# A weight chunk of 512 KB in one transfer, or in two of 256 KB

### What does this kernel compute?

```python
h = h + hybrid_mixer(rms_norm(h), w_in, w_q_up, w_kv_up, conv_w, ..., w_mix_out)   # attention and convolution
h = h + memory_cross_attention(rms_norm(h), mem, ..., w_mem_q, w_mem_kv, w_mem_out)
h = h + peer_channel_mixer(rms_norm(h), w_peer_query, peer_sub_keys, peer_u, peer_v)
return rms_norm(h, final_norm_g)

# peer_channel_mixer: each token chooses 8 x 16 = 128 of 16384 experts
a = gelu(einsum('thkd,td->thk', peer_u[idx], x))     # 128 gathered rows of 1024 per token
out = einsum('thk,thkd->td', a * gates, peer_v[idx]) # and 128 more
```

### What does the change do?

Each weight chunk of 1024 columns is brought by two transfers, of 512 columns each (128 pieces of 2 KB, 256 KB), one after the other on the same queue and to the same place. Both raise the place's semaphore by 16, so the count that TensorE waits for is the sum over all transfers that the place has had so far. TensorE still waits once for the whole chunk. Narrower chunks come as before.

```diff
--- before.py
+++ after.py
@@ -545,8 +545,12 @@
                         kfull[:, :, :].rearrange("p h d -> p (h d)")[:, 0:512])[b]
             return early_home(k)[:, b * 512:(b + 1) * 512] if k < 3 else early_home(k)[:, 2 * b:2 * b + 2, :]
 
+        def transfers(n):
+
+            return 2 if WEIGHTS[CHUNKS[n][1]][2] > 512 else 1
+
         def chunk_landed(n):
-            return w_landed[place(n)], 16 * (n // WRING + 1)
+            return w_landed[place(n)], 16 * sum(transfers(m) for m in range(n % WRING, n + 1, WRING))
 
         def scores_number(t, banks):
 
@@ -632,6 +636,11 @@
                     sp.dma_start(wring[:, place(n), 0:2 * cols].rearrange("p (a c) -> p a c", a=2),
                                  dram[name][2 * k * P:2 * (k + 1) * P, col:col + cols]
                                  .rearrange("(a p) c -> p a c", p=P)).then_inc(w_landed[place(n)], 16)
+                elif cols > 512:
+                    for b in range(2):
+                        sp.dma_start(wring[:, place(n), half(b)],
+                                     dram[name][k * P:(k + 1) * P, col + b * 512:col + (b + 1) * 512]) \
+                          .then_inc(w_landed[place(n)], 16)
                 else:
                     sp.dma_start(wring[:, place(n), 0:cols], dram[name][k * P:(k + 1) * P, col:col + cols]) \
                       .then_inc(w_landed[place(n)], 16)
```

### Where does the old version spend its time?

The page is one execution under the profiler, slowest core; times in us unless marked ns, Lnnn a source line. Parts: engine busy times, 40 slices in busy tenths (PEclk is TensorE's granted clock), DMA queues, the critical chain, the costliest instruction groups (busy, mean ns, idle before and its releaser), DMA issues.

```text
span 1729.0 us, 14754 instructions
## 1 busy us (share of the span) xinstructions
PE 1289.3 (75%) x3852; PEld 639.0 (37%) x3852; DVE 1278.5 (74%) x2688; ACT 679.2 (39%) x1926; POOL 1043.9 (60%) x1031
## 2 busy tenths in 40 slices
PE   7999797867868678987777687988777755555555
PEld 3445445533423234643433233653433321111111
DVE  1912789796657779978756787979665998988776
ACT  2322348643322346853422244964323232122112
POOL 0000467776656666777665666777655677777773
PEclk9999999999988898989889788998899988888877
DMA  9376999999999999999999999999999999999996
GB/s 339 110 242 227 372 378 409 408 409 409 409 409 409 408 407 404 377 407 409 409 409 409 409 410 409 391 382 409 409 410 410 409 403 409 409 410 409 409 410 276
DMA packets 189652, 663.62 MB, mean 384 GB/s; under 512 B 22145, under 2 KB 29697, under 8 KB 189313
## 3 DMA queue, kind: packets, MB, share of 16 engines
q0 software_dynamic: 147456, 536.94, 78.3%
q1 hardware_dynamic: 41536, 123.91, 19.1%
q10 hardware_dynamic: 576, 1.84, 0.3%
HBM read 660.50 MB, written 2.10 MB: 383 GB/s over the span
## 4 chain that ended last, share of the span: by engine, by line
DMA 39%; PE 21%; POOL 13%; DVE 11%; issue 8%; ACT 8%; SPq 0%; DVEq 0%; ACTq 0%; POOLq 0%
DMA ring<-in_peer_v,idx 24%; DMA ring<-in_peer_u,idx 14%; POOL ring L709 13%; PE acc L1670 5%; DVE ring L1320 4%; PE g L1477 4%; ACT arena L845 2%; DVE y L1337 2%; PE g L1452 2%; PE g L1464 2%; PE acc L1464 1%; PE tp L1395 1%; ACT ta L803 1%; PE g L1457 1%; PE g L1635 1%
## 5 line engine op out<-in xcount | busy, mean ns | idle before, releaser
L1670 PE MATMUL acc<-ring,diag 128*128 128x512 f32 x1024 | 599.7, 716 | 349.3 <-DMA ring<-in_peer_v,idx 320.7
L709 POOL DMA_INDIRECT ring<-in_peer_u,idx x512 | 511.8, 1000 | 372.6 <-DVE idx L1286 188.7
L709 POOL DMA_INDIRECT ring<-in_peer_v,idx x512 | 531.6, 1038 | 291.3 <-PE acc L1670 127.9
L1320 DVE CUSTOM_DVE_ANT_0 ring<-ring,g 128x1024 f32<-128x1024 f32 x500 | 603.7, 1215 | 67.0 <-DMA ring<-in_peer_u,idx 63.6
L1670 PEld LDWEIGHTS acc<-ring,diag 128*128 128x128 f32 x1024 | 202.8, 216 | 657.0 <-issue 601.2
L1337 DVE SCALAR_TENSOR_TENSOR y<-ring,weight,y 128x1024 f32<-128x1024 f32 x196 | 251.5, 1283 | 177.7 <-DMA ring<-in_peer_v,idx 160.4
L949 ACT ACTIVATE gelu_a<-a_all 128x2 f32<-128x2 f32 x256 | 51.6, 201 | 640.6 <-DVE a_all L1320 639.7
L1477 PE MATMUL g<-wring,ta 128*128 128x512 f32 x608 | 287.1, 615 | 8.7 <-ACT ta L860 5.9
L1477 PEld LDWEIGHTS g<-wring,ta 128*128 128x128 f32 x608 | 120.4, 200 | 163.7 <-issue 148.5
L845 ACT ACTIVATE arena<-ident,conv_wT 128x128 f32<-128x128 f32 x372 | 116.7, 388 | 41.3 <-PE tp L1602 40.9
L952 ACT ACTIVATE weight<-gate,gelu_a 128x1 f32<-128x1 f32 x512 | 123.0, 287 | 8.4
(11 more groups left out here) (230 smaller groups left out, 1143.1 us busy)
## 6 DMA issues: line engine op xcount, KB each, us to landing
wring<-in_w_peer_query SPq DMA_DIRECT2D x56, 512.0 KB, 6.9
wring<-in_w_mix_out SPq DMA_DIRECT2D x32, 512.0 KB, 7.3
wring<-in_w_mem_q SPq DMA_DIRECT2D x32, 512.0 KB, 7.1
wring<-in_w_mem_out SPq DMA_DIRECT2D x32, 512.0 KB, 7.2
wring<-in_w_in SPq DMA_DIRECT2D x26, 512.0 KB, 7.9
wring<-in_w_mem_kv SPq DMA_DIRECT2D x16, 512.0 KB, 5.1
ring<-in_peer_u,idx POOLq DMA_INDIRECT x512, 12.7
ring<-in_peer_v,idx POOLq DMA_INDIRECT x512, 12.7
```

What stands on the lines that cost most here:

```text
L709: pool.indirect_dma_start(ring[:, number % RING, :], None, dram[table], bass.IndirectOffsetOnAxis(ap=idx[:, t % 2, s:s + 1], axis=0)) \
L1320: dve.tensor_tensor_reduce(out=ring[:, number % RING, :], in0=ring[:, number % RING, :], in1=row_of(t) if in_sbuf else g23, scale=1.0, sca ...
L1670: ins = pe.matmul(acc[:, b * 512:(b + 1) * 512], diag[:, n % DIAGS, :], ring[:, number % RING, b * 512:(b + 1) * 512], start=beat == 0, st ...
```

### How long did it take before?

| | before |
|---|---|
| median of 3 runs | 1730.08 us (1724.78 to 1731.58) |
| profiled execution | 1730.79 us, its span 1729.0 us |
| busy: PE, DVE, POOL, ACT | 75%, 74%, 60%, 39% of the span |
| moved by DMA | 663.62 MB, mean 384 GB/s |
| queue of the gathers (q0) | 147456 packets, 536.94 MB, 78.3% of the time of 16 DMA engines |
| queue of the weights (q1) | 41536 packets, 123.91 MB, 19.1% |

### Did it help?

Change in run time: +1.0%.

| | before | after |
|---|---|---|
| median | 1727.24 us (5 runs) | 1745.54 us (5 runs, 1742.46 to 1748.14) |
| ratio, 95% interval | 1 | 1.0103 (1.0090 to 1.0116), 16 to 20 us longer |
| profiled execution, its span | 1730.79 us, 1729.0 us | 1748.14 us, 1746.2 us |

The kernel became 1.0% slower, beyond the upper end of the predicted range (1743 us). The page of the kernel after: GB/s in the 40 slices (now 43.7 us each), the chain by engine, the group that answers to line 1457 of before, the issues of one weight, and the two queues.

The account below looks back on a forecast made before the run. The prediction took the DMA engines to bound the kernel after the first 180 us. It added 2.5 us for smaller pieces and 0.5 us for the first 180 us: 1730 + 3 = 1733 us, range 1724 to 1743.

Parts of the forecast that it names:

- the DMA engines bound the kernel from about 180 us on: After the first 180 us: DMA engines at 403 to 410 GB/s in most slices, leading the chain of waits with 39%.
- the first 180 us add 0.5 us: First 180 us: TensorE waits for w_in chunks only 1.1 us in all ahead of line 1457, so 0.5 us more.
- the small pieces cost little, 2.5 us in all: Split chunks travelling beside the gathers: at most 4% of 177 us, 7 us; mostly overlapped, so 2.5 us taken.
- the landing time grows by 1 to 3 us: Weight chunks, issue to landing: 7.1 us may grow by 1 to 3 us if queues take turns piece by piece.
- four chunks of lead, about 12 us, hide the landing: Weight ring: places are refilled four chunks ahead, about 12 us at two chunks per 6 us beat; landing stays mostly hidden.
- The costlier case that it named: TensorE waits in order for late chunks, ahead of products that free ring places: about 1745 us; slower overall had 0.24.
- The gain by yielding to the gathers: Smaller weight pieces yield DMA engines to the gathers; 10 us off DMA's chain share would give 1720 us; faster overall had 0.10.

### Why was the prediction wrong?

The prediction was 1733 us: 3 us for dearer pieces, nearly all of their cost hidden, and a landing that grows without being felt. The kernel took 1745.54 us, 17.8 us or 1.0% more than before. The cause is the size of the pieces, 2 KB instead of 4 KB: with each chunk in one transfer again, but of 2 KB pieces, the kernel took 1745.18 us, the same as with two transfers. Two effects make the loss up. Splitting only the 8 chunks that travel when the gathers begin cost 5.7 us, by a late weight there; splitting all the others cost 12.4 us, mostly by DMA time. Two steps of the prediction failed: it took 2.5 us for the DMA time of the small pieces, and it held the later landing of the chunks for hidden, apart from 0.5 us.

- **That the DMA engines bound the kernel from about 180 us on: right in the main.** Where weights travel the rate fell from 409 to 402-406 GB/s in most slices with the engines as busy as before, and the same 405 MB took 1008 us instead of 1000 us. Behind the last weight both kernels run at 409 GB/s. There are short gaps, before as after: in the 40 us from 226 us on the kernel before moved only 366 and 384 GB/s.
- **That the first 180 us add 0.5 us: nearly right.** The kernel was 1.0 us late at 186 us.
- **That the small pieces cost little, 2.5 us in all: this term failed, it measured about four times that.** The prediction had read 4% more queue time per MB from the latent chunks (pieces of 1664 bytes), 7 us over 177 us of weights, and then cut it to 2.5 us because the total rate was 409 GB/s in that stretch as in the other. That cut was the fault. The weights were 2.23 of 12.26 MB there, and 4% of a fifth is 0.8%, 3 GB/s in a stretch of 30 us whose own slices swing between 392 and 423: too little to read from it that nothing is lost. With 2 KB pieces the weight queue took 2.66 us per MB instead of 2.51, 6% more, so the 7 us were low as well: 6% of 177 us is 11 us. Single packets say the same: a 4 KB piece took 163.5 ns, a 2 KB piece 86.1 ns, which with one more completion of 9 ns makes 0.08 us for a chunk and 11 us for the 138 chunks. The drift measured between 226 and 1285 us was 8.0 us for 120 chunks, 0.07 us each, or 9 us for 138. The engines had hardly a gap before, so queue time of this kind is not hidden.
- **That the landing time grows by 1 to 3 us, if the queues take turns piece by piece: right in the mechanism, too small in size.** The queues do take turns, 1139 packets of one to 1138 of the other. But with one transfer of 2 KB pieces a chunk landed in 10.4 to 13.4 us in the median in the steady part, where it had been 6.9 to 8.0 us, and where the first 13 gathers are posted one after the other, a chunk of the changed kernel took 15.94 us instead of 8.65 us.
- **That four chunks of lead, about 12 us, hide the landing: this step failed at the start of the gathers.** The 12 us were reckoned from a beat of 6 us, of the steady part. Even there TensorE uses a `w_in` chunk in 2.6 us, a lead of 10 us, and it now waited 16.3 us in all for them. In the first tile TensorE uses a chunk in 1.8 us, as nothing is woven in, so the lead there is 7 us, less than the 8.65 us that the chunk took already before. TensorE stood still for 7.6 us instead of 1.9 us, all behind it came 7 us later than before, the ring filled with rows that nothing had used, and the DMA engines fell to 331 GB/s for 20 us (409 before). With only these 8 chunks split the kernel took 1733.4 us beside 1727.8 us: by the medians of 10 and 13 runs the lost time was not given back, since the DMA engines bound the kernel from there on. One profiled execution of that kernel had made up nearly all of it by 631 us, within the spread of single executions, so how firmly the time stays lost is less sure than that it was lost.
- **The costlier case that it named, TensorE waiting in order for late chunks, 1745 us: the time came true, but by luck, for it came mostly by another road.** It holds for the start of the gathers, 5.7 us. For the rest it doesn't: with the 18 `w_in` chunks alone split TensorE waited 10.1 us for them and the kernel took 1.7 us more (0 to 4), and with all split but these and the first 8, TensorE waited for none after 240 us and the kernel still took 10 us more (7 to 14). That part is the DMA time of more and smaller packets.
- **The gain by yielding to the gathers: did not come.** The gathers had a larger share, but their rows landed in 12.8 us in the median as before (12.7), since the bytes per us were at their ceiling.

By the times of single packets the pieces carry nearly all of this: of the 79 ns that a split chunk costs each engine, 9 ns are the second completion. The Trainium skill, page "DMA: Bandwidth & Descriptors", section "Why small descriptors are slow (HBM only)", gives a fixed overhead of about 3 cycles for each packet inside the DMA engine. The trace agrees that there is a fixed cost: two pieces of 2 KB took 8.7 ns more than one of 4 KB. The 0.08 us a chunk are an estimate, which adds up packet times although they overlap a little (the queues' shares come to 103%). For the 138 chunks it gives 11 us, within the interval of the 12.4 us measured (8 to 17 us); what it leaves is open.

### What carries over to other kernels?

- Where the DMA engines are busy with hardly a gap, price a transfer by its packets as well as its bytes: here halving pieces of 4 KB cost 6% of the weights' DMA time and 1% of the kernel. A queue-time difference read in such a stretch is to be counted in full; an unchanged total rate over 30 us doesn't refute 1%.
- If two queues take turns packet by packet, the piece size sets their shares. A queue whose pieces are halved falls behind just where the other posts a burst, so the lead of a prefetch has to be checked at its tightest place, by the pace there, and not by the average.
- Time that a bounding engine stands dry once, at the start of a long bound stretch, tends to stay lost to the end: the 5.7 us of the 8 chunks were still there in the medians 1500 us later. To see so little, compare medians of many runs and not one pair of traces.

### What did the runs show of the hardware?

- Transfers of 64 rows of 4 KB to 64 partitions ran at about 225 to 236 GB/s, where the kernel before, with 128 partitions in each transfer, had 341 GB/s in the mean over the same 43 us and up to 437 in a slice. With all 194 chunks fetched so, in two halves, the kernel took 1954.5 us instead of 1727.8 us, although the pieces were as large as before.
- Two queues with unequal pieces got equal numbers of packets: 1139 to 1138 with 2 KB against 4 KB, 517 to 513 with 4 KB against 4 KB, and 1110 to 1111 with twice as many pieces in each transfer of the one queue. Followed packet by packet, the counts of the first and the third stay within 6 of each other over 15 us, so the turns change with every piece.
- In the steady part a 4 KB piece took 163.5 ns, one of 2 KB 86.1 ns, one of 1664 bytes 69.9 ns and a completion 9 ns: a smaller piece is dearer for each byte by 5% at 2 KB.
